# TensorE's waits for its own products, the turning of the merged blocks, and the row order of the dense weights

## The diff under test

Three things change, all behind w_in.

1. TensorE no longer waits for its own products. A half that ends a product is counted by the semaphore of its last matmuls (`blk_ready`), the others by `half_used`; `wait_halves` tells ACT and the queue which count stands for n halves. The semaphores `chunk_used` and `mT_ps` are gone.
2. Merged block n-1 is turned behind the attention projection of block n, and the last block behind the second of the four halves of the first output product. ACT's and DVE's parts move along. The low parts of the first two blocks go to another buffer (`st`), since their old place is still read.
3. In the weights of glu, the two projections and w_out, row block k is now the 128 rows from 128k on, where before partition p held the rows pK to pK+K-1. The sources of all transposes change from columns with a stride to contiguous ones. w_in keeps its order.

```diff
+        st_r = short("st", 2048)
...
-        mT_l = z_r[:, 4096:8192].rearrange("p (k t) -> p k t", k=KT)
-        mT_lo, mT_lo2 = [mT_l[:, k] for k in range(KT)], [mT_l[:, 2 * n:2 * n + 2] for n in range(8)]
+        mT_l = [st_r[:, 0:1024], st_r[:, 1024:2048], z_r[:, 5120:6144], z_r[:, 6144:7168]]
+        mT_l = [m.rearrange("p (k t) -> p k t", k=4) for m in mT_l]
...
         def blocks_of(wap, kt_total):
-            return wap.rearrange("(p k) n -> p k n", k=kt_total)
-
-        win = blocks_of(a["w_in"][0], KT)
+            return wap.rearrange("(k p) n -> p k n", k=kt_total)
+
+        win = a["w_in"][0].rearrange("(p k) n -> p k n", k=KT)
...
+        def wait_halves(eng, n):
+
+            products = n // 2 if n <= 20 else 10 + (n - 20) // 4
+            if n in (20, 24, 28, 32, 36) or (n < 20 and n % 2 == 0):
+                eng.wait_ge(S["blk_ready"], 32 + 2 * products)
+            else:
+                eng.wait_ge(S["half_used"], n - products)
...
-                    sp.wait_ge(S["chunk_used"], k - DENSE_SLOTS + 1)
+                    wait_halves(sp, 2 * (k - DENSE_SLOTS + 1))
...
                 if c == 0:
-                    sp.wait_ge(S["mT_ps"], 1)
+                    sp.wait_ge(S["a_ready"], LO_A0 + 20)
...
                 elif hc >= 8:
-                    act.wait_ge(S["half_used"], hc - 3)
+                    wait_halves(act, hc - 3)
...
-            for hc in range(9, 24):
+            for hc in range(9, N_HALF):
                 high(hc)
-            for n in range(8):
-                a_job(mT_hi[:, 2 * n:2 * n + 2].rearrange("p k t -> p (k t)"), BLK)
-            for hc in range(24, N_HALF):
-                high(hc)
+                if hc in (12, 16, 20, 24):
+                    for n in (2 * (hc // 4 - 3), 2 * (hc // 4 - 3) + 1):
+                        a_job(mT_hi[:, 2 * n:2 * n + 2].rearrange("p k t -> p (k t)"), BLK)
...
                     v.tensor_tensor(ga_t[:, t, cols], ga_t[:, t, cols], pb[t][:], ALU.mult).then_inc(S["out_free"], 1)
+                if n:
+                    low_x(mT_hi, mT_lo2, 2, 2 * (n - 1))
                 low(2)
...
                 steps(ins)
+                v.sem_inc(S["mrg_ok"], 1)
                 if n < 3:
                     low(2)
-            v.sem_inc(S["mrg_ok"], 1)
-            low_x(mT_hi, mT_lo2, 8)
...
-                low(4 if n < 3 else 2)
+                low(2)
+                if n == 0:
+                    low_x(mT_hi, mT_lo2, 2, 6)
+                if n < 3:
+                    low(2)
...
-                            ins = pe.transpose(bank[:, (2 * k + t) * P:(2 * k + t + 1) * P], sv[:, t, :, 2 * n + k], ident[:])
+                            ins = pe.transpose(bank[:, (2 * k + t) * P:(2 * k + t + 1) * P], src[:, t, (2 * n + k) * P:(2 * n + k + 1) * P], ident[:])
...
-                pe.wait_ge(S["blk_ready"], 32 + 2 * n + 2)
-                pe.sem_inc(S["half_used"], 1)
-                pe.sem_inc(S["chunk_used"], 1)
...
-                    br += 2
-                    pe.wait_ge(S["blk_ready"], br)
-                    pe.sem_inc(S["half_used"], 1)
-                    pe.sem_inc(S["chunk_used"], 1)
-            pe.wait_ge(S["mrg_ok"], 1)
-            turn(gs_t, KT)
-            pe.wait_ge(S["a_ready"], aj[0])
-            pe.sem_inc(S["mT_ps"], 1)
+                    if b0 == 0 and n:
+                        pe.wait_ge(S["mrg_ok"], n)
+                        turn(gs_t, KT, (2 * n - 2, 2 * n - 1))
...
-                    if c == 1:
-                        pe.wait_ge(S["half_used"], hc)
-                        pe.sem_inc(S["chunk_used"], 1)
-                pe.wait_ge(S["blk_ready"], 52 + 2 * n + 2)
-                pe.sem_inc(S["half_used"], 1)
-                pe.sem_inc(S["chunk_used"], 1)
+                    if c == 1 and n == 0:
+                        pe.wait_ge(S["mrg_ok"], 4)
+                        turn(gs_t, KT, (6, 7))
```

More of the change, by code:

```diff
@@ L222, in hybrid_block @@
         oT_lo, oT_lo2 = pieces(3 * W, 4)
-        mT_l = z_r[:, 4096:8192].rearrange("p (k t) -> p k t", k=KT)
-        mT_lo, mT_lo2 = [mT_l[:, k] for k in range(KT)], [mT_l[:, 2 * n:2 * n + 2] for n in range(8)]
+        mT_l = [st_r[:, 0:1024], st_r[:, 1024:2048], z_r[:, 5120:6144], z_r[:, 6144:7168]]
+        mT_l = [m.rearrange("p (k t) -> p k t", k=4) for m in mT_l]
+        mT_lo, mT_lo2 = [mT_l[k // 4][:, k % 4] for k in range(KT)], [mT_l[n // 2][:, 2 * (n % 2):2 * (n % 2) + 2] for n in range(8)]
         def hi_slot(hc):
@@ L242, in hybrid_block @@
         h2T = [(sml, ypk)[n // 2][:, (n % 2) * W:(n % 2 + 1) * W].rearrange("p (k t) -> p k t", k=4) for n in range(4)]
-        sq8 = st[:, 1600:1608].rearrange("p (t n) -> p t n", t=TT)
+        sq8 = ang[:, 8:16].rearrange("p (t n) -> p t n", t=TT)
         gu = z[:, 4096:5120].rearrange("p (c f) -> p c f", c=2)
@@ L277, in hybrid_block @@
             "x_in norms_in lam_in dt_in b_in c_re_in c_im_in consts_in rw_in ident_ok mask_ok st0_ok ss_done root_done "
-            "rstd_ok dve act pool pe_params v_ready v_free a_ready a_free chunk_used blk_ready blk_free "
+            "rstd_ok dve act pool pe_params v_ready v_free a_ready a_free blk_ready blk_free "
             "out_free dt_spread dt_done mag_done arg_done sin_done bp_ok bp_used cbd_ok up_ok uj_in ut_ok "
@@ L281, in hybrid_block @@
             "qk_rot nmx_ok ex_ok am_ok osq_ok ort_ok oa_ok glu_pre glu_sig y2_ok mrg_ok x_again scan "
-            "cbd_zero scan_ok sbd_zero lsum_ok lexp_ok mT_ps xfree ss2_done root2_done lg_ps gex_in gex_ok m_ok cnt_ps tab_ok "
+            "cbd_zero scan_ok sbd_zero lsum_ok lexp_ok xfree ss2_done root2_done lg_ps gex_in gex_ok m_ok cnt_ps tab_ok "
             "iota_ok acc_ok tabc_ok tab_ps fw_in sel_ok xg_ps xg_sb xt_ps xt_sb gate_ps gate_sb up_ps up_sb "
@@ L444, in _ @@
                 if c == 0:
-                    sp.wait_ge(S["mT_ps"], 1)
+                    sp.wait_ge(S["a_ready"], LO_A0 + 20)
                 elif c == 3:
-                    sp.wait_ge(S["half_used"], N_HALF - 2)
+                    wait_halves(sp, N_HALF - 2)
                 elif c == 4:
-                    sp.wait_ge(S["half_used"], N_HALF)
+                    wait_halves(sp, N_HALF)
                 else:
-                    sp.wait_ge(S["chunk_used"], N_DENSE - (3 - c if c < 3 else 0))
+                    wait_halves(sp, 2 * (N_DENSE - (3 - c if c < 3 else 0)))
                 fill(c, src, kind)
@@ L610, in high @@
                 if 2 <= hc < 6:
-                    act.wait_ge(S["half_used"], hc - 1)
+                    wait_halves(act, hc - 1)
                 elif 6 <= hc < 8:
@@ L1104, in low, with low_x @@
                                     ALU.subtract).then_inc(S["lo_ok"], 1)
-            def low_x(hi, lo2, n_banks):
-                for n in range(n_banks):
+            def low_x(hi, lo2, n_banks, n0=0):
+                for n in range(n0, n0 + n_banks):
                     m = LO_A0 + lo[1]
@@ L1160, in _ @@
             v.tensor_reduce(q32, ident[:].rearrange("p (g s) -> p s g", g=4), AX.X, ALU.add)
-            steps(v.memset(rs[:, 0:16], -3.0e38))
             def h2T_out(n):
@@ L1178, in _ @@
                     h2T_out(n - 1)
+            steps(v.memset(rs[:, 0:16], -3.0e38))
             v.wait_ge(S["ss2_done"], 8)
@@ L1563, in _, with turn @@
             lo = [0]
-            def turn(src, nk):
-                sv = src.rearrange("p t (c k) -> p t c k", k=nk)
-                for n in range(nk // 2):
+            def turn(src, nk, banks=None):
+                for n in banks or range(nk // 2):
                     bank = a_bank()
@@ L1627, in _ @@
                     hc += 1
-                pe.wait_ge(S["blk_ready"], 32 + 2 * n + 2)
-                pe.sem_inc(S["half_used"], 1)
-                pe.sem_inc(S["chunk_used"], 1)
-            br = 36
             for n in range(4):
```

## The program it belongs to

```python
z = rms_norm(x, norm1_w) @ w_in                     # 256 x 8192
u, q, k, v = z[..., :1024], z[..., 1024:2048], z[..., 2048:3072], z[..., 3072:4096]
g_ssm, g_attn = sigmoid(z[..., 4096:6144]), sigmoid(z[..., 6144:])
y = gelu(s5_scan(u) + d_skip * u)
y_ssm = y * sigmoid(y @ glu_w + glu_b)              # glu_w 1024 x 1024
y_attn = subln(diff_attention(q, k, v))             # 256 x 1024
merged = g_ssm * (y_ssm @ w_proj_ssm) + g_attn * (y_attn @ w_proj_attn)   # both 1024 x 2048
x = x + merged @ w_out                              # 2048 x 2048
h2 = rms_norm(x, norm2_w)
x = x + hierarchical_moe(h2, ...)                   # router, then SwiGLU experts, 2048 x 512 each
return rms_norm(x, final_norm_w)
```

## The kernel as it stood

| what | value |
|---|---|
| median of 3 runs | 1777.14 us (1770.13 to 1778.79) |
| the profiled execution | 1777.3 us, span 1775.6 us |
| PE busy | 1428.9 us (80%) |
| DVE busy | 914.1 us (51%) |
| ACT busy | 561.4 us (32%) |
| chain that ended last, by engine | PE 46%; DMA 39%; DVE 7%; ACT 4% |
| PE busy, PEclk, DMA, 660 to 680 us | 15.59 us, 0.66, 106 GB/s |
| PE busy, PEclk, DMA, 700 to 720 us | 19.85 us, 1.00, 210 GB/s |
| PE busy, PEclk, DMA, 820 to 840 us | 15.30 us, 1.00, 416 GB/s |
| PEclk, 645 to 662 us; 662 to 675 us | 1.00; 0.61 |
| ring<-in_w_out, 2048 KB, issue to landing | 7.6 us |
| ring<-in_w_proj_attn, 2048 KB, issue to landing | 9.2 us |

### Profiler output for the unedited kernel

How to read it: one execution, slowest core, us unless ns; L and a number is a source line. 1 busy time by engine, 2 the same in 40 slices (tenths; PEclk the granted TensorE clock), 3 DMA queues, 4 the chain that set the end, 5 groups by cost and what they waited for, 6 DMA issues and landing times.

```text
span 1775.6 us, 23467 instructions
## 1 busy us (share of the span) xinstructions
PE 1428.9 (80%) x8518; PEld 814.0 (46%) x8519; DVE 914.1 (51%) x1781; ACT 561.4 (32%) x780; POOL 27.3 (2%) x35
## 2 busy tenths in 40 slices
PE   5999997899989999978776777677677776767775
PEld 4777876777867777752222222222222222222221
DVE  4845586757685655544444444435355453535354
ACT  4533244346644333312221222222222222222222
POOL 1000000000000000000000000000000000000000
PEclk9977798999999998989999898989999989998997
DMA  5742164546446563659999999999969999999995
GB/s 183 185 109 82 60 210 136 169 147 187 155 130 213 162 226 133 237 211 402 417 419 417 419 417 418 417 418 418 417 270 420 416 419 416 420 416 419 417 419 226
DMA packets 144652, 522.59 MB, mean 294 GB/s; under 512 B 21856, under 2 KB 26400, under 8 KB 111200
## 3 DMA queue, kind: packets, MB, share of 16 engines
q1 hardware_dynamic: 142448, 520.40, 76.0%
q0 software_dynamic: 400, 1.32, 0.2%
q10 hardware_dynamic: 1760, 0.28, 0.1%
HBM read 515.41 MB, written 2.10 MB: 291 GB/s over the span
## 4 chain that ended last, share of the span: by engine, by line
PE 46%; DMA 39%; DVE 7%; ACT 4%; issue 3%; SPq 1%; ACTq 1%; DVEq 0%; PEldq 0%
DMA r<-in_expert_w_up 38%; PE pb L1436 17%; PE pb L1590 11%; PE pb L1737 7%; PE pb L1771 2%; PE pb L1482 2%; DVE ring_r L793 1%; PE pb L1704 1%; PE pb L1472 1%; PE pb L1785 1%; SPq L441 1%; PE pb L1575 1%; ACTq L307 1%; PE pb L1786 1%; ACT L708 1%
## 5 line engine op out<-in xcount | busy, mean ns | idle before, releaser
L1436 PE MATMUL pb<-ring_r,ht_r 128*128 128x512 f32 x1024 | 330.7, 405 | 20.2 <-DVE ring_r L793 16.5
L1436 PEld LDWEIGHTS pb<-ring_r,ht_r 128*128 128x128 f32 x1024 | 196.5, 195 | 71.6 <-issue 16.2
L484 ACT ACTIVATE ring_r<-ring 128x1024 fp32r<-128x1024 f32 x128 | 134.7, 1058 | 198.5 <-PE pb L1436 155.0
L793 DVE TENSOR_TENSOR ring_r<-ring,ring_r 128x1024 fp32r<-128x1024 f32 x128 | 154.6, 1222 | 77.1 <-ACT ring_r L484 54.1
L1348 DVE TENSOR_TENSOR xa<-xa,pb 128x512 f32<-128x512 f32 x264 | 169.1, 681 | 10.2 <-PE pb L1786 10.0
L1785 PE MATMUL pb<-z_r,ht_r 128*128 128x512 f32 x264 | 125.9, 477 | 43.6 <-PE pb L1771 22.1
L712 ACT ACTIVATE z_r<-pb 128x512 fp32r<-128x512 f32 x132 | 78.8, 597 | 247.1 <-PE pb L1771 247.1
L1341 DVE TENSOR_TENSOR ypk_r<-pb,z_r 128x512 fp32r<-128x512 f32 x132 | 91.3, 692 | 125.6 <-ACT z_r L712 125.6
L1737 PE MATMUL pb<-r,ht 128*32 128x512 f32 x528 | 86.2, 784 | 75.3 <-DMA r<-in_expert_w_up 75.3
L1737 PE MATMUL pb<-ring,ht 128*32 128x512 f32 x1056 | 126.3, 595 | 9.6 <-DMA ring<-in_expert_w_up 9.6
L1785 PEld LDWEIGHTS pb<-z_r,ht_r 128*128 128x128 f32 x264 | 52.2, 198 | 177.5 <-DVE xa L1348 109.8
(11 more groups left out here) (320 smaller groups left out, 1851.9 us busy)
## 6 DMA issues: line engine op xcount, KB each, us to landing
ring<-in_w_in SPq DMA_DIRECT2D x128, 512.0 KB, 3.8
s<-in_expert_w_gate SPq DMA_DIRECT2D x32, 2048.0 KB, 21.6
ring<-in_expert_w_gate SPq DMA_DIRECT2D x32, 2048.0 KB, 23.4
ring<-in_expert_w_up SPq DMA_DIRECT2D x32, 2048.0 KB, 25.6
r<-in_expert_w_up SPq DMA_DIRECT2D x32, 2048.0 KB, 26.9
r<-in_expert_w_down SPq DMA_DIRECT2D x32, 2048.0 KB, 23.3
ring<-in_expert_w_down SPq DMA_DIRECT2D x32, 2048.0 KB, 23.1
ring<-in_w_out SPq DMA_DIRECT2D x8, 2048.0 KB, 7.6
```

The costliest lines, as they stand in the source:

```text
L484: act.activation(ring_r[:, hi_piece(p)], ring[:, raw_piece(p)], ACT.Copy).then_inc(S["whi_ok"], 1)
L793: v.tensor_tensor(ring_r[:, raw_piece(p)], ring[:, raw_piece(p)], ring_r[:, hi_piece(p)].bitcast(F32), ALU.subtract).then_inc(S["wlo_ok"], 1)
L1436: ins = pe.matmul(pb[b0 + t][:], x_, w_[:, kk, :], start=(kt == 0 and j == 0), stop=(kt == KT - 1 and j == 2))
```

## On the chip

Change in run time: -0.91%.

The changed kernel takes 1759.23 us as the median of 5 runs (1757.81 to 1760.55), against 1775.12 us for the kernel before (1770.13 to 1778.79). The ratio is 0.9909, with a 95% interval of 0.989 to 0.9927, so the change saves 13 to 19.5 us, at the median 15.9 us. The forecast was 1760 us in a range of 1754 to 1769.

A forecast was written before the change was run, and what follows sets the result against it. TensorE was taken to bound the dense stretch and weight transfers the expert loop after it. Savings of 4.2 + 1.0 + 3.5 + 9.3 = 18 us, taken as 17, gave 1760 us, range 1754 to 1769.

The forecast's parts named there:

- the expert loop passes on whatever is saved: Last 900 us or so: the loop waits for weights, so time saved before it reaches the end undiminished.
- the waits of TensorE for its own products: Dense stretch, product boundaries: 0.6 us per wait; 4.2 us in gate and attention projections, 1.0 behind glu, 3.5 in output projection.
- the stop at the merged blocks: Between last projection and first output matmul: 12.4 us idle plus 2.0 for the clock, less 5.1 for transposes, gains 9.3 us.
- the row order gives nothing: Dense weight transfers: contiguous rows keep 2 KB pieces and should change nothing, as those transfers are not waited for.
- 5.1 were allowed: Cost of the 32 remaining transposes: 4.3 us at full clock plus some 0.8 for the switches.
- the whole idle time of the stop: Last projection matmul to first output matmul: 12.4 us, one matmul's own 0.2 taken off, all counted as saved.
- 2.0 us for the slow clock behind the stop: Start of output projection: first 48 matmuls take 12.7 instead of 11.2 us and start the next ones 2 us late.
- slack everywhere in the stretch: Dense stretch, about 540 to 775 us: TensorE is the limit; DVE, ACT and the 2 MB transfers have slack.
- The strongest way to be slower: Dense weights: 2 MB transfers slow from 9 to about 14 us, losing 36 us, about 1795 us; slower: 0.03.

## Afterwards

### Why the prediction was right

The prediction said that the expert loop passes on whatever is saved in the dense stretch, that 8.7 us come from the waits of TensorE for its own products and 9.3 us from the stop at the merged blocks, and that the row order gives nothing: 1760 us. The changed kernel takes 1759.23 us, a ratio of 0.9909 (0.989 to 0.9927).

**The main cause.** TensorE sets the pace of the dense stretch, and two kinds of idle time are gone from it. Between the profiled executions the stretch from its first to its last matmul fell from 227.3 to 210.0 us, by 17.3 us. About half is the stop at the merged blocks. With all blocks turned in one go again, and nothing else undone, the stretch is 218.2 us, 8.2 us more; with the waits and counts in place the stop costs the same, 8.3 us (225.9 with the new row order alone, 217.6 with the blocks turned one by one as well). The other half is the boundary of each product: waits and counts put back together cost 7.6 us (217.6 against 210.0). The two parts and the 1.4 us between the kernel before and the one with the row order alone make up the 17.3.

**The expert loop passes it on.** This step held. From the last dense matmul to the end 1004.4 to 1006.2 us passed in all eight profiled executions, wherever that matmul started between 750.5 and 771.5 us.

**The waits: right in sum, wrong in what they were put down to.** The prediction read 0.6 us at each boundary as the price of the wait. With the waits alone put back a boundary's step grew only from 0.23 to 0.44 us, and the stretch from 210.0 to 214.3. The rest came from the semaphore counts that stood behind each wait: with two of them the step is 0.85, as before the change, and with the counts but no wait it is 0.22. The predicted 8.7 us measured 7.6. In that difference the changed kernel pays 1.6 us for a fall of the clock that the other kernel doesn't have (it is told below), so the boundaries by themselves are worth some 9.2 us, an estimate from 7.6 and 1.6. The Trainium skill, "TensorE: Matmul & The Clock Gate", section "Step-by-step: what each phase is for", says that the drain of one matmul overlaps the fill of the next when the next is already queued. The trace agrees: queued matmuls start 0.23 us apart, and 0.44 when the second waits for the end of the first.

**The stop: 9.3 us foretold, 8.2 to 8.3 measured.** The mechanism was right, some of its terms were not. Matmul to matmul it fell from 12.61 to 1.17 us; 32 transposes moved behind matmuls and cost four times 0.87 us, or 3.5 us, where 5.1 were allowed. Part of the price was indeed the clock, which was granted at 0.50 from 665 to about 678 us, into the output projection: with useless transposes that kept TensorE busy the clock stayed at 1.00 and the stretch shrank by 2.5 us. The larger part was the exchange with ACT and DVE. The prediction counted the whole idle time of the stop as saved, but 0.9 us of it stays, the step of 1.17 us less 0.23. Its 2.0 us for the slow clock behind the stop were too much by some 0.5: the first 48 output matmuls took 12.7 us and 48 at full clock 11.2, which is 1.5, and the rest is the wait in the middle of that product, which it had already counted among the boundaries.

**What the prediction missed.** A faster TensorE comes sooner to the next thing it must wait for. The prediction gave DVE and ACT slack everywhere in the stretch. At the turning of the gated state-space output TensorE waits for DVE, which first makes the low parts of two weight halves and only then splits the turned bank, as the chain of waits of the changed kernel shows:

```profile
569.40 1.93 ACT r_r L627
571.35 4.49 DVE ring_r L1113 x2
575.85 0.61 DVE z_r L1122
```

That idle time between two groups of transposes was 1.06 us before and is 2.20 us now. Behind the longer one the granted clock fell to 0.50 from 578 to 581 us, and 96 matmuls took 23.4 us instead of 21.8. The timeline of TensorE in the changed kernel,

```profile
573.36 1.03 PE L1589 MATMUL pb<-ident,st 128*128 128x128 f32 x8
576.59 1.23 PE L1589 MATMUL pb<-ident,st 128*128 128x128 f32 x8 [2.20 <-DVE z_r L1122]
```

and its windows (us, length, PE busy, PEclk, DMA share, GB/s):

```profile
574.00:578.00 4.00, 1.80 (x14) 0.99 0.74 242
578.00:581.00 3.00, 3.00 (x9) 0.50 0.99 376
581.00:584.00 3.00, 3.00 (x14) 0.94 0.00 0
```

The two together gave back 2.7 us. The same fall of the clock is there in the kernel that turns all merged blocks in one go and in the one with the counts but no wait, which have no own waits either and sat idle 2.19 us at this place. It is not there in the kernels whose waits stand, idle 1.52 us with the waits alone and 1.06 to 1.07 with the counts too. That the longer idle time brings the fall about at this place rests on this pairing; it wasn't tried by itself.

**Luck in the number.** The forecast took 17 us off and the stretch gave 17.3, but its terms missed in both directions: the stop gave about 1 us less than foretold and the boundaries 1.1 less, while 1.4 us came with the row order, which was to give nothing; 1.0 of these are a clock that fell later in one execution.

**The strongest way to be slower** was a slower landing of the weights in the new row order. It didn't happen: 2 MB landed after 7.9 to 8.8 us in the kernel with the row order alone, against 7.6 to 9.2 before, and that kernel's ratio is 0.999 (0.9977 to 1.0003).

**What stays open.** The whole times don't follow the dense stretch one to one. The kernel with the stop put back took 1761.39 us, 13.5 less than before, while its stretch explains 9.1; the one with the waits alone back took 1759.63 us, 15.2 less, with 13.0 explained. Against the 1759.23 us of the changed kernel, measured on another occasion, that is only 2.2 and 0.4 us, so the whole times alone show neither part's price. The difference lies ahead of the dense stretch. In the profiled executions the first dense matmul starts anywhere from 535.6 us (stop put back) to 545.6 us (row order alone), though the instructions ahead of it are the same, and the mean granted clock from 100 to 220 us was 0.77 in the first and 0.71 in the second. Ten runs of the one kernel with the row order alone spread from 1769.18 to 1779.41 us, so chance can be as large as this; whether it explains the medians wasn't tried. The split above therefore rests on the stretch of one profiled execution each.

### What to carry to other kernels

Don't let the engine that sets the pace wait for its own last result only to tell others of it: attach the semaphore to the last matmul, and let the others count it. Here a count on TensorE's own queue was free while matmuls were queued ahead of it, and two of them cost 0.4 us behind a wait. Where a stage must be complete before it is turned, look whether another order of the weight rows lets it be turned in parts, behind products that run anyway. Then look at the next wait, as the faster engine reaches it sooner; here it sat idle 2.2 us there and its clock fell.

### What the runs showed of the hardware that was not expected

- Semaphore counts by TensorE cost time behind a wait for its own last matmul (step 0.44 us with the wait alone, 0.53 with one count, 0.85 with two; one count stands in the middle of an output product, two at a product's end) and nothing without the wait (0.22).
- An idle time of about 2.2 us was followed by a fall of the clock from 1.00 to 0.50, in the kernel before at the stop and in the changed kernel at the turning of the state-space output. In the kernel before the clock then stayed low through the transposes, with 0.65 us idle between groups, and the first output matmuls. In the kernel with the row order alone, after the same 2.17 us idle, it fell only behind the first eight transposes. With 1.06 and 1.52 us idle at the turning of the state-space output it didn't fall there.
- The engine named as releaser was wrong at the boundaries: rows there name DVE for a gap of 0.45 us that TensorE's own wait and counts made.
